# Moving the h tiles 64 bytes off the weight ring, and the value weights and ks level with their partners

## The edit

Each slot of `w_hi` and `w_lo` is 1056 floats apart instead of 1024 (a multiple of 128 bytes as before). Sixteen floats (64 bytes) are put ahead of h, and 16 more come with it, so that every tile behind h stays where it was modulo 128 bytes. Another 16 ahead of `ks_hi` move ks by 64 bytes. In the value projections' units (chunks 2 and 5) the weights begin 16 floats into the slot (`LEVEL`), in all others at its start (`AWAY`); `TURN` is not used. In the last turn of a row-wise phase, where h's space holds four weight units, these begin 16 floats into it. No matmul, transfer or wait is added or taken away.

```diff
+PITCH = UNIT + 32
+AWAY, LEVEL, TURN = (0, 512), (16, 528), (16, 544)
+def lanes_mix(u):
+    u %= U_MIX
+    return LEVEL if u // UNITS_CHUNK in (2, 5) else AWAY
...
-        w_hi = sb("w_hi", [P, RING, UNIT], F32R)
-        w_lo = sb("w_lo", [P, RING, UNIT], F32R)
-        h_hi = sb("h_hi", [P, KT, T], F32R)
-        h_lo = sb("h_lo", [P, KT, T], F32R)
+        w_hi = sb("w_hi", [P, RING, PITCH], F32R)
+        w_lo = sb("w_lo", [P, RING, PITCH], F32R)
+        sb("h_shift", [P, 16])
+        h = sb("h", [P, 2 * KT * T + 16], F32R)
+        h_hi, h_lo = (h[:, i * KT * T:(i + 1) * KT * T].rearrange("p (k t) -> p k t", t=T) for i in range(2))
...
+        sb("ks_shift", [P, 16], stack=branch)
         ks_hi = sb("ks_hi", [P, RING, T], F32R, stack=branch)
...
-        h_units = [part[:].rearrange("p k t -> p (k t)").rearrange("p (s c) -> p s c", c=UNIT) for part in (h_hi, h_lo)]
+        h_units = [h[:, 16 + i * KT * T:16 + (i + 1) * KT * T].rearrange("p (s c) -> p s c", c=UNIT) for i in range(2)]
...
+        def in_lanes(part, slot, lanes):
+            if lanes is TURN:
+                return part[:, slot, :].rearrange("p (a c) -> p a c", a=2)[:, :, 16:528]
+            return part[:, slot, lanes[0]:lanes[0] + UNIT].rearrange("p (a c) -> p a c", a=2)
...
-                copy(w_hi[:, slot, :], raw[:, slot, :]).then_inc(hi_done, 1)
+                copy(in_lanes(w_hi, slot, lanes), raw_halves(slot)).then_inc(hi_done, 1)
...
-                        c = kk * 512 + t * P
+                        c = lanes[kk] + t * P
...
-                                     w_hi[:, slot, kk * 512:kk * 512 + 512], w_lo[:, slot, kk * 512:kk * 512 + 512],
+                                     w_hi[:, slot, LEVEL[kk]:LEVEL[kk] + 512], w_lo[:, slot, LEVEL[kk]:LEVEL[kk] + 512],
```

More of the change, by code:

```diff
@@ L83, with lanes_chunk @@
 UNITS = BASE_DOWN + TURNS_DOWN * U_DOWN
+AWAY, LEVEL, TURN = (0, 512), (16, 528), (16, 544)
+def lanes_mix(u):
+    u %= U_MIX
+    return LEVEL if u // UNITS_CHUNK in (2, 5) else AWAY
+def lanes_chunk(u):
+    return AWAY
 C_MCW, C_MCB = 0, 128
@@ L335, in last_split, with raw_halves @@
             hi, lo = (w_hi, w_lo) if u < RING else (h_units[0], h_units[1])
-            return hi[:, u % RING, :], lo[:, u % RING, :]
+            return hi[:, u % RING, 0:UNIT], lo[:, u % RING, 0:UNIT]
+        def in_lanes(part, slot, lanes):
+            if lanes is TURN:
+                return part[:, slot, :].rearrange("p (a c) -> p a c", a=2)[:, :, 16:528]
+            return part[:, slot, lanes[0]:lanes[0] + UNIT].rearrange("p (a c) -> p a c", a=2)
+        def raw_halves(slot):
+            return raw[:, slot, :].rearrange("p (a c) -> p a c", a=2)
         def next_tile(u, first, last):
@@ L517, in copy, with split, split_ahead @@
                 return nc.scalar.activation(out_ap, in_ap, ACT.Copy, scale=scale)
-            def split(n4, n, slot):
+            def split(n4, n, slot, lanes):
                 scalar.wait_ge(raw_loaded[slot], n4 * 16 + 16)
                 scalar.wait_ge(pe_done, n + 1)
-                copy(w_hi[:, slot, :], raw[:, slot, :]).then_inc(hi_done, 1)
-            def split_ahead(turn, per_turn, base, u):
+                copy(in_lanes(w_hi, slot, lanes), raw_halves(slot)).then_inc(hi_done, 1)
+            def split_ahead(turn, per_turn, base, u, lanes):
                 u += LOOKAHEAD
-                split(turn * (per_turn // RING) + (base + u) // RING, turn * per_turn + (base + u), u % RING)
+                split(turn * (per_turn // RING) + (base + u) // RING, turn * per_turn + (base + u), u % RING, lanes(u))
             def banks(lo, n, k):
@@ L567, in _ @@
             scalar.wait_ge(chan_ready, 1)
-            split(0, 0, 0)
+            split(0, 0, 0, lanes_mix(0))
             norm_tiles(0, C_GPM)
             for u in range(1, LOOKAHEAD):
-                split(0, u, u)
+                split(0, u, u, lanes_mix(u))
             scalar.wait_ge(gates_psum, 1)
@@ L597, in _ @@
                 for u in range(U_MIX):
-                    split_ahead(g, U_MIX, BASE_MIX, u)
+                    split_ahead(g, U_MIX, BASE_MIX, u, lanes_mix)
                     if u == 7:
@@ L681, in _ @@
                 for u in range(U_BR):
-                    split_ahead(g, U_BR, BASE_BR, u)
+                    split_ahead(g, U_BR, BASE_BR, u, lanes_chunk)
                     if u == 7:
@@ L705, in turn @@
                         if not last:
-                            split_ahead(g, per_turn, base, u)
+                            split_ahead(g, per_turn, base, u, lambda _: AWAY)
                         elif u + LOOKAHEAD < per_turn:
@@ L745, in first_up_split @@
                 scalar.wait_ge(raw_loaded[u], BASE_UP // RING * 16 + 16)
-                copy(w_hi[:, u, :], raw[:, u, :]).then_inc(hi_done, 1)
+                copy(in_lanes(w_hi, u, lanes_chunk(u)), raw_halves(u)).then_inc(hi_done, 1)
             output_squares(0, 0)
@@ L777, in up_turn @@
                 for u in range(U_UP):
-                    split_ahead(g, U_UP, BASE_UP, u)
+                    split_ahead(g, U_UP, BASE_UP, u, lanes_chunk)
                     if u == 0 and not first:
@@ L809, in stt, with split, split_ahead @@
                 return nc.vector.scalar_tensor_tensor(out=out_ap, in0=in0, scalar=scalar, in1=in1, op0=op0, op1=op1)
-            def split(n, slot):
+            def split(n, slot, lanes):
                 vec.wait_ge(hi_done, n + 1)
-                nc.vector.tensor_tensor(w_lo[:, slot, :], raw[:, slot, :], w_hi[:, slot, :].bitcast(F32),
-                                        ALU.subtract).then_inc(lo_done, 1)
-            def split_ahead(turn, per_turn, base, u):
+                nc.vector.tensor_tensor(in_lanes(w_lo, slot, lanes), raw_halves(slot),
+                                        in_lanes(w_hi, slot, lanes).bitcast(F32), ALU.subtract).then_inc(lo_done, 1)
+            def split_ahead(turn, per_turn, base, u, lanes):
                 u += LOOKAHEAD
-                split(turn * per_turn + (base + u), u % RING)
+                split(turn * per_turn + (base + u), u % RING, lanes(u))
             def norm_tiles(count, gain, halfway=None):
@@ L851, in _ @@
             ins.then_inc(wif_ready, 1)
-            split(0, 0)
+            split(0, 0, lanes_mix(0))
             norm_tiles(0, C_GPM)
             for u in range(1, LOOKAHEAD):
-                split(u, u)
+                split(u, u, lanes_mix(u))
             vec.wait_ge(lam_loaded, 16)
@@ L1057, in _ @@
             residual(1, 0, x1, x1_ready)
-            split(BASE_UP, 0)
-            split(BASE_UP + 1, 1)
+            split(BASE_UP, 0, lanes_chunk(0))
+            split(BASE_UP + 1, 1, lanes_chunk(1))
             normed(1, xn, x1, TB)
-            norm_tiles(KT, C_GPF, lambda: split(BASE_UP + 2, 2))
+            norm_tiles(KT, C_GPF, lambda: split(BASE_UP + 2, 2, lanes_chunk(2)))
             def value_head(g):
@@ L1117, in ready, with unit_channels @@
                 pe.wait_ge(lo_done, n + 1 + RING)
-            def unit_channels(u, pair, a_hi_t, a_lo_t):
+            def unit_channels(u, pair, a_hi_t, a_lo_t, lanes):
                 slot = u % RING
@@ L1213, in _ @@
                     else:
-                        unit_channels(u, c % 2, h_hi, h_lo)
+                        unit_channels(u, c % 2, h_hi, h_lo, lanes_mix(u))
                     if u == 17:
@@ L1275, in _ @@
                     ready(g * U_BR + (BASE_BR + u))
-                    unit_channels(u, (2, 0, 1)[c], *((h_hi, h_lo), (hm_hi, hm_lo), (ha_hi, ha_lo))[c])
+                    unit_channels(u, (2, 0, 1)[c], *((h_hi, h_lo), (hm_hi, hm_lo), (ha_hi, ha_lo))[c], lanes_chunk(u))
             def rows_unit(u, b, first, last, banks=range(2)):
@@ L1281, in rows_unit @@
                 hi, lo = last_split(u) if last else (w_hi[:, u % RING, :], w_lo[:, u % RING, :])
+                at = AWAY
                 for part in (ks_hi, ks_lo):
@@ L1285, in rows_unit @@
                         o = ps[:, 4 * b + half * 2 + n, :]
-                        ins = nc.tensor.matmul(o, a, hi[:, n * 512:n * 512 + 512],
+                        ins = nc.tensor.matmul(o, a, hi[:, at[n]:at[n] + 512],
                                                start=first and kslot == 0 and part is ks_hi,
@@ L1289, in rows_unit @@
                         if part is ks_hi:
-                            nc.tensor.matmul(o, a, lo[:, n * 512:n * 512 + 512],
+                            nc.tensor.matmul(o, a, lo[:, at[n]:at[n] + 512],
                                              start=False, stop=False, skip_group_check=True)
@@ L1343, in _ @@
                     ready(g * U_UP + (BASE_UP + u))
-                    unit_channels(u, u // UNITS_CHUNK, h_hi, h_lo)
+                    unit_channels(u, u // UNITS_CHUNK, h_hi, h_lo, lanes_chunk(u))
             def down_banks(half):
```

## What the kernel has to compute

```python
h = rmsnorm(x, g_pre_mix[l])
proj = h @ w_in[l]
m_qk, m_v, m_o, m_if, a_q, a_k, a_v, merge = jnp.split(proj, IN_SPLITS, axis=-1)
...                                    # conv + silu, chunked mLSTM, head norm -> hm
y_m = (jax.nn.sigmoid(m_o) * hm) @ w_branch_m[l]
...                                    # differential attention, head norm -> ha
y_a = ha.reshape(B, S, A_WIDTH) @ w_branch_a[l]
g_m, g_a = jnp.split(jax.nn.sigmoid(merge), 2, axis=-1)
mix = (g_m * y_m + g_a * y_a) @ w_out[l]
x = x + rmsnorm(mix, g_post_mix[l])
h = rmsnorm(x, g_pre_ffn[l])
u = causal_dwconv(h @ w_up[l], ffn_conv_w[l], ffn_conv_b[l])
gate, val = jnp.split(u, 2, axis=-1)
y = (jax.nn.gelu(gate, approximate=True) * val) @ w_down[l]
x = x + rmsnorm(y, g_post_ffn[l])
```

## The kernel as it stood

| what | value |
|---|---|
| median of three runs | 1935.09 us (1934.67 to 1935.78) |
| profiled execution, its own time | 1934.15 us |
| its span in the profile | 1932.4 us |
| TensorE matmul busy (PE) | 1901.5 us, 98% |
| TensorE weight load busy (PEld) | 1805.6 us, 93% |
| VectorE busy (DVE) | 1099.8 us, 57% |
| ScalarE busy (ACT) | 897.5 us, 46% |
| DMA | 351.35 MB, mean 182 GB/s |
| granted TensorE clock, mean | 0.996 |

### Its profile

The page is one execution under the profiler, slowest core; times in us unless marked ns, Lnnn a source line. Parts: engine busy times, 40 slices in busy tenths (PEclk is TensorE's granted clock), DMA queues, the critical chain, the costliest instruction groups (busy, mean ns, idle before and its releaser), DMA issues.

```text
span 1932.4 us, 35840 instructions
## 1 busy us (share of the span) xinstructions
PE 1901.5 (98%) x13774; PEld 1805.6 (93%) x13774; DVE 1099.8 (57%) x1287; ACT 897.5 (46%) x1159; POOL 74.9 (4%) x103
## 2 busy tenths in 40 slices
PE   6999999999999999999999998999999999999998
PEld 6999999999999999999999888999999999988886
DVE  5555555645655466444554556666666666755545
ACT  5444445444544455443434455454444554544443
POOL 4600000000000000000000000000000000000000
PEclk9999999999999999999999998999999999999999
DMA  6655655566555655565665754666666666565554
GB/s 206 197 174 165 181 172 172 174 175 175 170 179 170 177 166 180 170 191 190 185 191 190 256 177 142 182 183 181 183 184 183 179 182 183 182 214 190 192 189 141
DMA packets 166294, 351.35 MB, mean 182 GB/s; under 512 B 12916, under 2 KB 13517, under 8 KB 165581
## 3 DMA queue, kind: packets, MB, share of 16 engines
q1 hardware_dynamic: 165005, 344.40, 58.5%
q10 hardware_dynamic: 848, 4.79, 0.6%
q0 software_dynamic: 368, 1.09, 0.2%
HBM read 348.12 MB, written 2.12 MB: 181 GB/s over the span
## 4 chain that ended last, share of the span: by engine, by line
issue 59%; PE 39%; SPq 0%; POOLq 0%; DVE 0%; DMA 0%; ACT 0%; POOL 0%; DVEq 0%; ACTq 0%
PE ps L1112 12%; PE ps L1114 12%; PE ps L1113 12%; PE ps L1174 1%; PE ps L1247 1%; PE ps L1224 0%; PE ps L1182 0%; DMA raw<-in_w_in 0%; POOLq L446 0%; PE ps L1223 0%; SPq L387 0%; POOL stat L447 0%; SPq L389 0%; PE ps L1230 0%; SPq L381 0%
## 5 line engine op out<-in xcount | busy, mean ns | idle before, releaser
L813 DVE TENSOR_TENSOR w_lo<-raw,w_hi 128x1024 fp32r<-128x1024 f32 x638 | 781.9, 1229 | 721.4 <-ACT w_hi L517 718.3
L517 ACT ACTIVATE w_hi<-raw 128x1024 fp32r<-128x1024 f32 x640 | 676.3, 1059 | 841.7 <-PE ps L1114 681.8
L1112 PE MATMUL ps<-h_hi,w_hi 128*128 128x256 f32 x3200 | 908.3, 284 | 0.0
L1114 PE MATMUL ps<-h_hi,w_lo 128*128 128x256 f32 x3200 | 905.7, 283 | 0.0
L1113 PE MATMUL ps<-h_lo,w_hi 128*128 128x256 f32 x3200 | 905.7, 283 | 0.0
L1112 PEld LDWEIGHTS ps<-h_hi,w_hi 128*128 128x128 f32 x3200 | 614.5, 192 | 0.5
L1113 PEld LDWEIGHTS ps<-h_lo,w_hi 128*128 128x128 f32 x3200 | 614.5, 192 | 0.5
L1114 PEld LDWEIGHTS ps<-h_hi,w_lo 128*128 128x128 f32 x3200 | 614.3, 192 | 0.0
L1286 PE MATMUL ps<-w_hi,ks_hi 128*128 128x512 f32 x448 | 176.0, 393 | 0.2 <-DVE ks_lo L809 0.2
L1290 PE MATMUL ps<-w_lo,ks_hi 128*128 128x512 f32 x448 | 175.1, 391 | 0.0
L1286 PE MATMUL ps<-w_hi,ks_lo 128*128 128x512 f32 x448 | 138.7, 391 | 0.0
(11 more groups left out here) (166 smaller groups left out, 1381.0 us busy)
## 6 DMA issues: line engine op xcount, KB each, us to landing
raw<-in_w_in SPq DMA_DIRECT2D x288, 512.0 KB, 3.7
raw<-in_w_up SPq DMA_DIRECT2D x176, 512.0 KB, 4.1
raw<-in_w_down SPq DMA_DIRECT2D x88, 512.0 KB, 4.6
raw<-in_w_branch_m SPq DMA_DIRECT2D x32, 512.0 KB, 4.7
raw<-in_w_branch_a SPq DMA_DIRECT2D x32, 512.0 KB, 4.6
raw<-in_w_out SPq DMA_DIRECT2D x32, 512.0 KB, 3.8
x<-in_x ACTq DMA_DIRECT2D x1, 2048.0 KB, 11.6
gm<-in_x SPq DMA_DIRECT2D x3, 512.0 KB, 6.5
```

Source lines behind the costliest of these rows:

```text
L517: return nc.scalar.activation(out_ap, in_ap, ACT.Copy, scale=scale)
L813: nc.vector.tensor_tensor(w_lo[:, slot, :], raw[:, slot, :], w_hi[:, slot, :].bitcast(F32), ALU.subtract).then_inc(lo_done, 1)
L1112: nc.tensor.matmul(out_ap, stat_hi, mov_hi, start=start, stop=False, skip_group_check=True)
L1114: return nc.tensor.matmul(out_ap, stat_lo, mov_hi, start=False, stop=stop, skip_group_check=True)
```

## A guess before measuring

The prediction took TensorE's matmul pace as the bound: 62 us less with h moving and 3 us less in the row-wise phases, together 65 us, to 1870 us; with 2 us allowed back in the mixer stage, 1872 us, range 1864 to 1885.

## Timing with the edit

The edit saved 3.0% of the run time.

The change took the kernel from 1934.88 to 1877.39 us (medians of four runs each; 1875.96 to 1879.14 after): ratio 0.9703, 95% interval 0.9686 to 0.972, 57.5 us less. The forecast was 1872 us, within 1864 to 1885.

What follows compares the result with a forecast made beforehand.

Steps and rivals of the forecast that it cites:

- TensorE sets the time: Up projection and branch stage: TensorE is busy without a gap at full clock, so the pace of its matmuls counts.
- h takes the pace of hm: Matmuls with h moving: 64 bytes off the ring they go from 119.8 to 113.3 ns; 9600 matmuls, 62 us less.
- The output and down projections get 2.2 ns quicker when ks comes level with the weights: Row-wise phases: from 64 bytes off to level, 228.9 to 226.7 ns on 1440 matmuls, 3 us less.
- The value projections keep their pace: Value projections: they stay level and keep their pace, 226.7 ns a matmul, so no time changes there.
- Some 2 us, up to 15, come back in the mixer stage: Mixer stage: a TensorE 5% quicker may meet unfinished attention and mLSTM chains; 2 us lost in the likeliest case, up to 15.
- The rival, that h and hm differ by something other than the 64 bytes: 9600 h matmuls keep 119.8 ns and the time stays at 1935 us; chance of within 0.2% 0.03.

## Afterwards

### Why the prediction was right in its direction and size, and where it missed

The main cause of the 57.5 us is the distance between the two operands of the 9600 matmuls with h moving. With weights and h at the same place modulo 256 bytes such a matmul came every 120.0 ns, with h 64 bytes off (64 or 192 modulo 256, by slot) every 113.4 ns: 63 us. It is shown by three things. The changed kernel with h's 64 bytes alone taken back took 1932.8 us, against 1934.8 before and 1877.4 after, with the h matmuls at 119.2 ns. With h where the change puts it and the weights moved along by the same 64 bytes it took 1932.65 us. And in that kernel the matmuls with hm and ha, which stayed where they were, slowed from 113.4 to 119.2 ns, because the weights came to lie level with them or 128 bytes off.

Point by point:

- **TensorE sets the time: right.** The forecast read it from stretches without a gap at full clock. 98% busy before and after, and the span fell by what its matmuls lost.
- **h takes the pace of hm, 6.5 ns less on 9600 matmuls, 62 us: right,** 6.6 ns and 63 us. Comparing two tiles that go through the same code at different places was enough to price it. That the pace held is in part luck. The forecast knew of one pace at this distance and the runs showed a second one, 117.7 ns. With the slots 4352 bytes apart the kernel took 1888 to 1909 us with h 64 bytes off in every slot, and 1874 to 1895 us with h 192 bytes off: six of these eight runs lie above the forecast's 1885, while the changed kernel's four lie within 3.2 us of each other.
- **The output and down projections get 2.2 ns quicker when ks comes level with the weights, 3 us: wrong in sign.** They got 1.2 ns slower, 1.8 us more. The step that failed took whole multiples of 128 bytes for level. The diff spaces the slots by 4224 bytes, 16.5 times 256, so ks is level modulo 256 with every other slot and 128 bytes off the rest: the first go at 227.9 ns, the others at 232.6 ns, where all had 228.9 ns before. With slots 4352 bytes apart and ks level modulo 256 with every slot, the matmuls with their weights in the ring went at 226.7 ns, the pace the forecast wanted.
- **The value projections keep their pace: wrong, 2.5 us.** The cause is the same: about 228 ns in the even slots, which are level modulo 256 with h, and about 233 ns in the odd ones, which lie 128 bytes off. With slots 4352 bytes apart, odd and even alike went at 226.7 ns away from interruptions, and the mean came back from 230.6 to 227.4 ns, where it was 227.3 before the change.
- **Some 2 us, up to 15, come back in the mixer stage from chains that a quicker TensorE meets unfinished: none came back so.** The longer gaps between the h matmuls there sum up to 4.9 us before and after. What the mixer stage does give back, 1.3 us, are stretches that begin at 117.7 ns and settle to 113.3 ns within two units.
- **The rival, that h and hm differ by something other than the 64 bytes: fell:** with only h's 64 bytes taken back, the kernel took 1932.8 us.

The forecast of 1872 us was 5.4 us low. The terms make it 5.8: 5 us for the row-wise phases (1.8 more where 3.2 less were summed) and 2.5 us for the value projections, less 1 us that h brought beyond the sum and 0.7 us, as 1.3 of the 2 us kept for the mixer were used.

### What to carry to other kernels

Where TensorE is the limit and each matmul has weights of its own, look at where its two operands lie in a partition against each other: two groups of rows with the same shapes and different paces are the sign, and 64 bytes of padding can be worth 5% of a matmul of 256 columns. Reckon the distance from the slots' spacing too, modulo 256 and not 128, for every slot of a ring: with 512 columns moving, level in all slots was best, with 256 columns 64 or 192 bytes off. Judge such a layout by several runs, since with slots 4352 bytes apart the same program came out 20 us apart from run to run.

### What the runs showed of the hardware that was not expected

In these runs the pace of a matmul stream depends on the distance modulo 256 bytes of the two operands (moving less stationary, by the declared sizes), and the best distance depends on the shape:

| distance modulo 256 | 256 columns moving | 512 columns moving |
|---|---|---|
| 0 | 120.0 ns | 226.7 ns (about 228 with the alternating slots) |
| 128 | 118.3 ns | 232.6 ns with the alternating slots, 233.2 ns without |
| 64 | 113.3 ns, or 117.7 ns | 228.9 ns |
| 192 | 113.3 ns, or 117.7 ns | 232.5 ns (seen with alternating slots alone) |

The Trainium skill says in "TensorE: Matmul & The Clock Gate", section "Step-by-step: what each phase is for", that streaming and weight loads read SBUF through ports of their own, so that loading the next weights takes no read bandwidth from the running matmul. The traces here agree that the two overlap (loads of 188 ns under matmuls that come every 113.3 ns), but not that they leave each other alone: the same load and the same stream cost 6.7 ns more when they lie level. A collision of the two reads in the memory would be one reading of a price that depends on their distance alone, but it is not shown: no run here looked inside, and the distance that costs most with 256 columns, level, costs least with 512.

At 64 or 192 bytes a stream of 256 columns has two paces, 113.3 and 117.7 ns. With all slots at one distance it keeps the pace that it took up until it is interrupted, by a gap of some 0.2 us or by matmuls of another kind. In the two traced runs with slots 4352 bytes apart, a stretch that was still at 117.7 ns after twelve matmuls stayed there to its next interruption: 17 of 30 stretches with h at 64 bytes, 14 of 30 with h at 192, the longest the up projection with some 4220 matmuls. At 192 bytes the same kernel took 1874 and 1894 us from run to run. In the changed kernel, whose slots alternate between 64 and 192 bytes off, nine stretches of more than one unit began at 117.7 ns, and all nine came down to 113.3 ns within two units, with no interruption. So the uneven spacing that costs 4.3 us in the 512-column phases is, as far as these traces show, what keeps the 63 us safe. The matmuls with hm and ha in the kernel before had slots at one distance and still went at 113.4 ns, so an even spacing does not always lose; what decides the pace that a stretch takes up stays open.
